# Seven half-size products for the first chunk of a two-block transformer kernel, with its input loaded by quadrants

## The chip, the core and the metric

One core of a Trainium2 chip runs one program. The metric is the device time of one execution in microseconds (us), median of several runs. The engines are TensorE (PE, with its weight loads as PEld), VectorE (DVE), ScalarE (ACT), GpSimd (POOL) and SyncE (SP). SP, ACT and POOL also issue DMAs: those of SP go to queue q1, those of ACT to q10, those of POOL to q0, and all three queues are served by the same 16 DMA engines.

## The reference

The input is x, 512 tokens of 2048 features, in f32. A first block projects x with w_in, cut by columns into attention queries and keys, an index branch, a gate and a state-space branch, and mixes, projects and normalizes. A second block does the same with other mixers and ends in a mixture of 32 experts. Only the start matters here:

```python
def first_block(x, w_in, w_out, conv_w, conv_b, ...):
    ...
    proj = h @ w_in[layer]
    ...
    o_ssd = _ssd_mixer(xbc, z_ssd, dt_raw, conv_w[layer], conv_b[layer], ...)
def second_block(x, c, w_mod, b_mod, mod_layer, ...):
    mod_shared = jax.nn.silu(c) @ w_mod + b_mod
```

The first 2048 computed columns of `h @ w_in` are the `xbc` part (columns 4688 to 6735), which goes through a convolution over time. `silu(c) @ w_mod` is a matrix-vector product with a 2048 x 12288 matrix. It doesn't depend on x, and its results are wanted only in the second block.

## The kernel before

All matrix work of the projections is cut into 27 chunks of 512 output columns (one is narrower). Chunks 0 to 3 are the four quarters of `xbc`, chunk 4 (`small`) has 96 columns, chunks 5 and 6 are `z`, and so on. The weights of a chunk come in four quarters (h, n): h is the half of the contraction (8 of 16 tiles of 128 features), n the half of the 512 columns. A quarter is 1 MB, and its runs in memory are 256 floats, 1 KB. Four slots in the region RW hold four quarters. SP walks the list of quarters in the order of use and waits on the semaphore `slot_free` before it overwrites a slot.

The input x lies transposed in RX: `X[:, kt, t]` is feature tile kt and token t. Before the change ACT issues its first two pieces (feature tiles 0 to 3 and 4 to 7, 1 MB each, whole rows of 512 tokens), and SP the rest (tiles 8 to 15, 2 MB) between its weight loads. Semaphores `x_first`, `x_part` and `x_landed` tell of the three; `x_first` also counts the first 512 KB of weights.

Chunks of the list `FAST` are computed as seven products of half size in place of eight (Winograd's form of Strassen's method), by `project_seven`. The left factor is x cut into quadrants: A11 (tokens 0 to 255, features 0 to 1023), A12 (the same tokens, later features), A21 and A22 (tokens 256 to 511). The right factor is the four weight quarters B11, B12, B21, B22. The products in the order of execution, with their left factor and what the right one needs, are:

- M1 = A11 with B11
- M5 = S1 with B12 - B11, where S1 = A21 + A22
- M2 = A12 with B21 (added onto M1 in its bank)
- M3 = S4 with B22 (added onto M5), where S4 = A12 - S2 and S2 = S1 - A11
- M6 = S2, M7 = S3 (= A11 - A21), M4 = A22, with further sums of the weight quarters

Each product is 16 matmuls of 256 columns, and each f32 matmul stands in the trace as two records, so a product is 32 records. DVE makes the sums: `sum_left` (S1, S2, S4, S3, in the region RM, used again by all the `xbc` chunks), `first_sum` (B12 - B11), `other_sums` (the later three), and `combine`, which adds the products up and frees their banks. ACT copies M1 and M5 out of their banks.

Chunk 0 is not in `FAST`: `project_first` computes it as 64 plain matmuls of 512 columns, quarter by quarter. DVE meanwhile makes `sum_left(1)` and the sum for chunk 1.

The product with `w_mod` is done on DVE in 96 steps (`mod_steps`): POOL loads 1 MB of `w_mod` into a ring of two slots in RG (it waits on `x_landed` before the first, then on `mod_used`), and DVE multiplies by one value of silu(c) per partition and adds. `MODS_AT` says after which of the 16 sixteenths (kt) of a chunk such a step stands. Nine steps stand ahead of chunk 1 (`MODS_AFTER_SUMS`, `MODS_AFTER_FIRST`), and 24 ahead of chunk 5. After the 16th, PE sums over partitions (`mod_sum`), and DVE takes the result (`mod_take`) at the place that `MODSUM_AT` gives.

Between chunks 0 and 1 PE turns a small table (`pack`), which waits for 22 small loads of SP. DVE then runs the convolution of the finished chunk in `work(c)`. PE claims a bank for each product and waits there until DVE or ACT have freed it; `other_pair` alternates the banks between chunks that follow each other in `FAST`.

## Time and profile before

| what | value |
|---|---|
| time, median of 3 runs | 1990.54 us (1987.9 to 1991.35) |
| the profiled execution | 1994.43 us, of which the span is 1992.7 us |
| PE busy | 1840.9 us, 92% of the span |
| DVE busy | 1112.3 us, 56% |
| ACT, POOL busy | 321.4 us, 180.4 us |
| DMA | 448.42 MB, mean 225 GB/s |

PE is busy nearly all the time until the routing of the second block (about 1440 us); behind that come the experts, whose weights arrive at some 400 GB/s. The span counts from the first to the last instruction; the execution's own time is 1.7 us longer.

### The profile page before, as it was taken

How to read it: one execution, taken by the hardware profiler on the slowest of the kernel's cores; microseconds unless marked ns; L12 is line 12 of the kernel's file. 1: busy time of each engine (PE TensorE's matmuls, PEld its weight loads, DVE VectorE, ACT ScalarE, POOL GpSimd, SP SyncE). 2: the span in 40 equal slices, each digit the busy share in tenths (PEclk: the TensorE clock that was granted, in tenths of full speed). 3: DMA queues.
4: the chain of work that ended last, by engine and by line, in shares of the span. 5: the costliest groups of instructions: out<-in, count | busy, mean ns of one | idle time of the engine just before them, and what ended most of it. 6: DMA issues, size and time to landing. Idle time of an engine off the chain costs nothing.

```text
span 1992.7 us, 24068 instructions
## 1 busy us (share of the span) xinstructions
PE 1840.9 (92%) x9846; PEld 1425.9 (72%) x9846; DVE 1112.3 (56%) x1582; ACT 321.4 (16%) x607; POOL 180.4 (9%) x190
## 2 busy tenths in 40 slices
PE   8999999999999999999999999999959987788776
PEld 3788988888688788788888888868845554444443
DVE  3776677643688777767785754655463322232222
ACT  0111221221311232000241112411310000000000
POOL 0000041000000000000000000000002211111211
PEclk9999999999999999999999999999969999999999
DMA  9554532222223556568555751054299999999996
GB/s 349 184 186 154 178 122 75 79 65 84 85 85 127 192 188 242 210 232 299 185 183 201 252 192 64 22 206 169 107 376 400 409 403 403 415 404 402 413 418 242
DMA packets 153228, 448.42 MB, mean 225 GB/s; under 512 B 19446, under 2 KB 118108, under 8 KB 126748
## 3 DMA queue, kind: packets, MB, share of 16 engines
q1 hardware_dynamic: 122012, 305.92, 40.3%
q0 software_dynamic: 24288, 118.32, 17.1%
q10 hardware_dynamic: 6816, 22.60, 3.1%
q8 instruction: 81, 1.33, 0.3%
q14 instruction: 31, 0.25, 0.0%
HBM read 440.42 MB, written 26.28 MB: 234 GB/s over the span
## 4 chain that ended last, share of the span: by engine, by line
PE 38%; DMA 20%; DVE 3%; issue 1%; ACT 0%; POOL 0%; DVEq 0%; POOLq 0%; SPq 0%; ACTq 0%
PE bank L1184 20%; DMA RW<-in_gate_up 9%; PE bank L1213 7%; PE bank L1380 3%; DMA RA<-xn_d,dt_ 3%; DMA RX<-in_gate_up 2%; DMA RG<-in_down 2%; DMA RM<-in_down 2%; PE bank L1391 2%; PE bank L1121 1%; DMA out<-RA,dt_ 1%; PE bank L934 1%; DVE RG L1996 1%; PE bank L1007 1%; DMA RG<-in_w_mod 1%
## 5 line engine op out<-in xcount | busy, mean ns | idle before, releaser
L1184 PE MATMUL bank<-RW,RX 128*128 128x256 f32 x1792 | 404.0, 383 | 4.8 <-PE bank L1184 2.1
L1184 PEld LDWEIGHTS bank<-RW,RX 128*128 128x128 f32 x1792 | 341.7, 192 | 61.4 <-issue 14.8
L1996 DVE SCALAR_TENSOR_TENSOR RG<-RG,ccol 128x2048 f32<-128x2048 f32 x90 | 211.6, 2352 | 91.9 <-DMA RG<-in_w_mod 85.0
L1987 DVE TENSOR_TENSOR RW<-RW 128x2048 f32<-128x2048 f32 (+1 forms) x84 | 188.3, 2247 | 90.9 <-PE bank L1184 65.1
L1184 PE MATMUL bank<-RW,RM 128*128 128x256 f32 x1056 | 236.6, 380 | 1.5 <-PE bank L1184 1.2
L1184 PEld LDWEIGHTS bank<-RW,RM 128*128 128x128 f32 x1056 | 199.6, 190 | 32.1 <-issue 5.5
L2978 DVE TENSOR_TENSOR RA<-RA,bank 128x128 f32<-128x128 f32 x34 | 9.8, 288 | 282.8 <-ACT RA L1956 282.6
L1451 ACT ACTIVATE RA<-bank 128x512 f32<-128x512 f32 (+3 forms) x155 | 79.0, 538 | 539.6 <-PE bank L1184 273.3
L852 POOL DMA_DIRECT2D RG<-in_w_mod x96 | 51.3, 534 | 986.5 <-DVE RG L1996 598.9
L1184 PE MATMUL bank<-RX,RW 128*128 128x256 f32 x544 | 122.3, 379 | 0.3 <-PE bank L1184 0.3
L1184 PEld LDWEIGHTS bank<-RX,RW 128*128 128x128 f32 x544 | 102.2, 190 | 15.0 <-issue 1.6
L1380 PE MATMUL bank<-RW,RG 128*64 128x256 f32 x768 | 88.5, 386 | 22.3 <-DMA RW<-in_gate_up 22.3
L1380 PE MATMUL bank<-RX,RG 128*64 128x256 f32 x768 | 88.8, 387 | 17.6 <-DMA RX<-in_gate_up 14.9
L1380 PEld LDWEIGHTS bank<-RW,RG 128*64 128x64 f32 x768 | 58.6, 139 | 56.5 <-issue 21.8
L1380 PEld LDWEIGHTS bank<-RX,RG 128*64 128x64 f32 x768 | 57.9, 139 | 52.1 <-issue 15.5
L874 POOL DMA_INDIRECT out<-RA,dt_ x34 | 54.3, 1598 | 411.9 <-DVE RA L2984 299.1
L1953 ACT ACTIVATE RA<-bank 128x256 f32<-128x256 f32 x34 | 13.1, 384 | 480.7 <-PE bank L1380 480.7
L1213 PE MATMUL bank<-RW,RM 128*128 128x256 f32 x384 | 84.1, 380 | 0.6 <-PE bank L1184 0.6
L1184 PE MATMUL bank<-RM,RW 128*128 128x256 f32 x384 | 84.1, 379 | 0.0
L1213 PEld LDWEIGHTS bank<-RW,RM 128*128 128x128 f32 x384 | 72.6, 190 | 12.0 <-issue 2.4
L1184 PEld LDWEIGHTS bank<-RM,RW 128*128 128x128 f32 x384 | 72.9, 190 | 10.7 <-issue 0.8
L2984 DVE SCALAR_TENSOR_TENSOR RA<-bank,RA 128x512 f32<-128x512 f32 x68 | 47.9, 746 | 47.1 <-PE bank L1391 47.1
(295 smaller groups left out, 2328.7 us busy)
## 6 DMA issues: line engine op xcount, KB each, us to landing
RG<-in_w_mod POOLq DMA_DIRECT2D x96, 1024.0 KB, 5.5
RW<-in_w_in SPq DMA_DIRECT2D x71, 1024.0 KB, 5.4
RX<-in_gate_up SPq DMA_DIRECT2D x22, 2048.0 KB, 42.1
RW<-in_gate_up SPq DMA_DIRECT2D x22, 2048.0 KB, 41.0
RG<-in_down SPq DMA_DIRECT2D x11, 2048.0 KB, 42.2
RM<-in_down SPq DMA_DIRECT2D x11, 2048.0 KB, 41.0
RM<-in_gate_up SPq DMA_DIRECT2D x10, 2048.0 KB, 42.4
RH<-in_gate_up SPq DMA_DIRECT2D x10, 2048.0 KB, 43.4
```

Of the source, the lines that this page charges most:

```text
L852: pool.dma_start(mring[:, s % 2, :], wm[:, kt, v * D:(v + 1) * D]).then_inc(mod_landed[s % 2], 16)
L874: pool.indirect_dma_start(out=out_rows, out_offset=bass.IndirectOffsetOnAxis(ap=index, axis=0), in_=yb[w], in_offset=None, bounds_check=2 ...
L934: ins = nc.tensor.transpose(bk[0:src.shape[1], n * P:n * P + src.shape[0]], src, ident[0:src.shape[0], 0:src.shape[0]])
L1007: nc.tensor.matmul(bk[:, (jj - j) * P:n], C["neg_from"] if jj == j else C["neg_ones"], tri(SPall, jj), start=False, stop=False, skip_group ...
L1184: ins = nc.tensor.matmul(bk[:, part], x, y, start=name not in ("M2", "M3") and k + j == 0, stop=k == half - 1, skip_group_check=True)
L1213: ins = nc.tensor.matmul(bk[:, 256 * n:256 * n + 256], act[:, ka, j * P:(j + 1) * P], quarter(c, q)[:, k, :], start=q == (0, 0) and k == 0 ...
L1380: ins = nc.tensor.matmul(ps[2][lo:lo + 64, 0:256], xgT[u][:, j, h, :], w[:, j, :], start=h + j == 0, stop=h + j == 8)
L1391: ins = nc.tensor.matmul(ps[4 + n][64 * half:64 * half + 64, :], hb[u][:, m, :], wd[:, 1024 * half + n * 512:1024 * half + (n + 1) * 512], ...
L1451: st.do(nc.scalar.activation(dst, src, func, **kw), s, v)
L1987: st.do(v.tensor_tensor(dst, x, y, op), s, n)
L1996: st.do(v.scalar_tensor_tensor(out=dst, in0=x, scalar=sc, in1=y, op0=op0, op1=op1), s, n)
L2984: ins = v.scalar_tensor_tensor(out=yb[u][:, part], in0=ps[4 + n][:, :], scalar=weight, in1=gate2[:, part], op0=ALU.mult, op1=ALU.mult)
```

## The change

Chunk 0 joins `FAST` and runs through `project_seven`; `project_first` goes. Since `other_pair` alternates along `FAST`, chunks 1 to 3 swap their pairs of banks. The input is loaded by ACT alone, in four pieces that follow the order of the products: A11 in two halves (512 KB each), then the later tokens A21 and A22 together (2 MB, new semaphore `x_later_tokens`), then A12 (1 MB, `x_landed`). Every run in memory is now 256 floats, 1 KB. DVE starts with `sum_first_input`, which interleaves the left sums with chunk 0's first weight sum. The nine steps ahead of chunk 1 move: six into chunk 0, one more each into chunks 1, 2 and 3. `mod_take(0)` moves from kt 10 to kt 14 of chunk 2, and the table `pack` is taken after chunk 0.

```diff
-        FAST_X, FAST_OUT = [1, 2, 3] + list(range(first["z"], first["za"] + 2)), [first["out"] + n for n in range(3)]
+        FAST_X, FAST_OUT = [0, 1, 2, 3] + list(range(first["z"], first["za"] + 2)), [first["out"] + n for n in range(3)]
...
-        MODS_AFTER_SUMS, MODS_AFTER_FIRST, MODS_AHEAD_OF_ROWS, MODS_BEHIND_ROWS = 7, 2, 2, 2
-        MODS_AT = {(c, kt): 1 for c, steps in ((1, (7, 8, 9, 10, 12)), (2, (7, 8, 10, 12)), (3, (7, 8, 9, 10, 12, 13)),
+        MODS_AHEAD_OF_ROWS, MODS_BEHIND_ROWS = 2, 2
+        MODS_AT = {(c, kt): 1 for c, steps in ((0, (6, 7, 8, 9, 10, 12)), (1, (7, 8, 9, 10, 12, 13)), (2, (7, 8, 10, 12, 15)), (3, (7, 8, 9, 10, 11, 12, 13)),
...
-                if n == 2:
-                    sp.dma_start(X[:, 8:KD, :], a["xt"][:, 8:KD, :]).then_inc(x_landed, 16)
...
-                    if name in ("M1", "M2", "M3"):
+                    if (c, name) == (0, "M1"):
+                        pe.wait_ge(sem("x_first"), 32)
+                    elif name in ("M1", "M2", "M3"):
                         s, count = load_of[c, q]
                         pe.wait_ge(w_landed[s], count)
+                    if (c, name) == (0, "M2"):
+                        pe.wait_ge(x_landed, 16)
...
+                        if (c, name, k) == (0, "M1", 4):
+                            s, count = load_of[c, q]
+                            pe.wait_ge(sem("x_part"), 16)
+                            pe.wait_ge(w_landed[s], count)
...
-            act.dma_start(X[:, 0:4, :], a["xt"][:, 0:4, :]).then_inc(sem("x_first"), 16)
-            act.dma_start(X[:, 4:8, :], a["xt"][:, 4:8, :]).then_inc(sem("x_part"), 16)
+            act.dma_start(X[:, 0:4, 0:256], a["xt"][:, 0:4, 0:256]).then_inc(sem("x_first"), 16)
+            act.dma_start(X[:, 4:8, 0:256], a["xt"][:, 4:8, 0:256]).then_inc(sem("x_part"), 16)
+            act.dma_start(X[:, :, 256:S], a["xt"][:, :, 256:S]).then_inc(sem("x_later_tokens"), 16)
+            act.dma_start(X[:, 8:KD, 0:256], a["xt"][:, 8:KD, 0:256]).then_inc(x_landed, 16)
...
+                    if c == 0:
+                        copy_product(c, "M1", raw(c, 0, 1))
+                        copy_product(c, "M5", raw(c, 1, 1))
...
+            def sum_first_input():
+
+                dve.wait_ge(sem("x_later_tokens"), 16)
+                tt_(left(0, "S1"), left(0, "A21"), left(0, "A22"), ALU.add, sem("left_sums"))
+                dve.wait_ge(sem("x_first"), 32)
+                first_sum(0)
+                dve.wait_ge(sem("x_part"), 16)
+                dve.wait_ge(sem("left_sums"), 1)
+                tt_(left(0, "S2"), left(0, "S1"), left(0, "A11"), ALU.subtract, sem("left_sums"))
+                dve.wait_ge(x_landed, 16)
+                st.settle()
+                sum_left_rest(0)
+                dve.wait_ge(sem("csil_ready"), 1)
```

PE's first instructions before the change (RX is x, RM holds the left sums, RW the weights; the first row is chunk 0, the second the table `pack`, then M1, M5, M2 and the next three products of chunk 1):

```order
L1153 MATMUL bank<-RX,RW 128x512 x64
L934 MATMUL bank<-cst,packrow 128x102
L1184 MATMUL bank<-RX,RW 128x256 x16
L1184 MATMUL bank<-RM,RW 128x256 x16
L1184 MATMUL bank<-RX,RW 128x256 x16
L1184 MATMUL bank<-RM,RW 128x256 x48
```

The same place after it, with the number of the bank (M1, M5, M2, M3, M6, M7, M4 of chunk 0, `pack`, and the first two products of chunk 1):

```order
L1166 MATMUL bank0<-RX,RW 128x256 x16
L1166 MATMUL bank1<-RM,RW 128x256 x16
L1166 MATMUL bank0<-RX,RW 128x256 x16
L1166 MATMUL bank1<-RM,RW 128x256 x16
L1166 MATMUL bank2<-RM,RW 128x256 x16
L1166 MATMUL bank3<-RM,RW 128x256 x16
L1166 MATMUL bank0<-RX,RW 128x256 x16
L932 MATMUL bank4<-cst,packrow 128x102
L1166 MATMUL bank2<-RX,RW 128x256 x16
L1166 MATMUL bank3<-RM,RW 128x256 x16
```

Before, the matmuls of chunk 0 read x and weights alone; now the second product reads RM, so it stands behind DVE's sums, and chunk 1 begins in bank 2. DVE's first instructions before, with the semaphores that each waits for (four left sums, then steps of the product with `w_mod`):

```order
L1987 TENSOR_TENSOR RM<-RX 128x2048 [waits x_landed,x_part,x_first]
L1987 TENSOR_TENSOR RM<-RM,RX 128x2048 [waits left_sums]
L1987 TENSOR_TENSOR RM<-RX,RM 128x2048 [waits left_sums]
L1987 TENSOR_TENSOR RM<-RX 128x2048
L1991 TENSOR_SCALAR RG<-RG,ccol 128x2048 [waits mod_landed0,csil_ready]
L1996 SCALAR_TENSOR_TENSOR RG<-RG,ccol 128x2048 [waits mod_used,mod_landed1]
```

DVE's first instructions after, down to the first of chunk 0's later weight sums:

```order
L1972 TENSOR_TENSOR RM<-RX 128x2048 [waits x_later_tokens]
L1972 TENSOR_TENSOR RW<-RW 128x2048 [waits w_landed1,w_landed0,x_first]
L1972 TENSOR_TENSOR RM<-RM,RX 128x2048 [waits left_sums,x_part]
L1972 TENSOR_TENSOR RM<-RX,RM 128x2048 [waits left_sums,x_landed]
L1972 TENSOR_TENSOR RM<-RX 128x2048
L1972 TENSOR_TENSOR RW<-RW 128x2048 [waits bank_full1,right_sums,w_landed3,csil_ready]
```

And the end of chunk 0 on DVE after the change, from the addition of M6 (`combine`) to the addition of M4:

```order
L1972 TENSOR_TENSOR RA<-RA,bank 128x2x256 [waits bank_full2,bank_free0]
L1981 SCALAR_TENSOR_TENSOR RG<-RG,ccol 128x2048 [waits bank_free2,mod_landed1]
L1972 TENSOR_TENSOR RA<-RA,bank 128x2x256 [waits bank_full3,bank_free2]
L1972 TENSOR_TENSOR RA<-RA,bank 128x2x256 [waits bank_full1]
L1972 TENSOR_TENSOR RA<-RA 128x2x256 [waits bank_free1,bank_free3]
L1972 TENSOR_TENSOR RW<-RW 128x2048 [waits w_landed1,w_landed3]
L1972 TENSOR_TENSOR RA<-RA,bank 128x2x256 [waits bank_full0]
```

The first weight sum of chunk 0 stands second now, behind S1. The modulation steps (`RG<-RG,ccol`) moved behind chunk 0's weight sums, and chunk 1's first sum (the `RW<-RW` row) stands behind all six of them.

## Rows read from the trace of the kernel before

**Rows 1.** The page: the span, and PE's busy tenths in 40 slices.

```profile
span 1992.7 us, 24068 instructions
PE   8999999999999999999999999999959987788776
```

**Rows 2.** Timeline of PE, 0 to 250 us: start, length, instruction, count, idle before.

```profile
9.93 43.62 PE L1153 MATMUL bank<-RX,RW 128*128 128x512 f32 x96 [9.93 <-DMA RW<-in_w_in]
53.70 13.97 PE L1153 MATMUL bank<-RX,RW 128*128 128x512 f32 x32
67.97 0.28 PE L934 MATMUL bank<-cst,packrow 102*128 102x102 f32 x1 [0.30 <-PE bank L1153]
68.09 7.14 PE L1184 MATMUL bank<-RX,RW 128*128 128x256 f32 x32
75.06 7.07 PE L1184 MATMUL bank<-RM,RW 128*128 128x256 f32 x32
...
88.88 20.88 PE L1184 MATMUL bank<-RM,RW 128*128 128x256 f32 x96
109.60 7.07 PE L1184 MATMUL bank<-RX,RW 128*128 128x256 f32 x32
...
220.97 14.43 PE L1116 MATMUL bank<-RW,RX 128*128 128x96 f32 x128
```

**Rows 3.** Timeline of PE's weight loads, 10 to 20 us, same columns.

```profile
11.80 0.34 PEld L1153 LDWEIGHTS bank<-RX,RW 128*128 128x128 f32 x1 [0.52 <-issue]
12.65 0.34 PEld L1153 LDWEIGHTS bank<-RX,RW 128*128 128x128 f32 x1 [0.52 <-issue]
...
15.19 0.19 PEld L1153 LDWEIGHTS bank<-RX,RW 128*128 128x128 f32 x1 [0.24 <-issue]
15.62 0.19 PEld L1153 LDWEIGHTS bank<-RX,RW 128*128 128x128 f32 x1 [0.24 <-issue]
```

**Rows 4.** DMA packets from 2 to 3 us.

```profile
DMA packets 19, 0.16 MB, mean 156 GB/s; under 512 B 0, under 2 KB 0, under 8 KB 0
```

**Rows 5.** DMA from 4 to 5 us: packets, MB, share of 16 engines by queue.

```profile
DMA packets 92, 0.42 MB, mean 417 GB/s; under 512 B 0, under 2 KB 47, under 8 KB 47
...
q10 hardware_dynamic: 45, 0.37, 86.9%
q1 hardware_dynamic: 47, 0.05, 13.5%
```

**Rows 6.** The same from 8 to 9 us, q10 alone.

```profile
q10 hardware_dynamic: 23, 0.06, 14.4%
```

**Rows 7.** The same from 12 to 13 us, where q1 has work alone.

```profile
DMA packets 342, 0.35 MB, mean 350 GB/s; under 512 B 0, under 2 KB 342, under 8 KB 342
...
q1 hardware_dynamic: 342, 0.35, 110.5%
```

**Rows 8.** Line 1454, the second piece of x: its issue, and issue to landing.

```profile
L1454 ACTq DMA_DIRECT2D RX<-in_xt x1: 448/448/448, 1.3 to 1.3; - x1
...
DMA to landing us min/median/max: 7.8/7.8/7.8
```

**Rows 9.** Timeline of DVE, 0 to 260 us.

```profile
19.73 2.29 DVE L1987 TENSOR_TENSOR RM<-RX 128x2048 f32<-128x2048 f32 x1 [19.73 <-DMA RX<-in_xt]
...
36.84 2.35 DVE L1996 SCALAR_TENSOR_TENSOR RG<-RG,ccol 128x2048 f32<-128x2048 f32 x1 [2.91 <-DMA RG<-in_w_mod]
...
214.08 2.35 DVE L1996 SCALAR_TENSOR_TENSOR RG<-RG,ccol 128x2048 f32<-128x2048 f32 x1
218.93 0.69 DVE L1987 TENSOR_TENSOR RA<-RA,bank 128x512 f32<-128x512 f32 x1 [2.49 <-PE bank L1184]
```

**Rows 10.** PE and the granted clock (PEclk) in later stretches with pauses.

```profile
core 0: us, PE busy (x) PEld busy (x) DVE busy (x) ACT busy (x) POOL busy (x), PEclk, DMA share, GB/s
...
1450.00:1460.00 10.00, 3.37 (x15) 3.30 (x16) 6.65 (x29) 0.20 (x1) 0.00 (x0) 0.50 1.00 426
...
1480.00:1490.00 10.00, 9.12 (x80) 7.17 (x78) 2.30 (x9) 1.95 (x3) 0.00 (x0) 1.00 0.98 397
```

**Rows 11.** Timeline of PE behind a pause at 801 us.

```profile
801.41 8.83 PE L1184 MATMUL bank<-RW,RX 128*128 128x256 f32 x32 [2.04 <-issue]
```

**Rows 12.** Line 852, the loads of w_mod in 0 to 120 us: issue to landing.

```profile
DMA to landing us min/median/max: 5.0/7.3/10.9
```

More of the change, by code:

```diff
@@ L475, in program @@
         MODS_AT.update({(18, 15): 4})
-        MODS_BEFORE_Z = MODS_AFTER_SUMS + MODS_AFTER_FIRST + sum(n for (c, _), n in MODS_AT.items() if c < Z_AT)
-        MODSUM_AT = {(2, 10): 0, (12, 12): 1, (14, 11): 2, (16, 11): 3, (19, 2): 4}
+        MODS_BEFORE_Z = sum(n for (c, _), n in MODS_AT.items() if c < Z_AT)
+        MODSUM_AT = {(2, 14): 0, (12, 12): 1, (14, 11): 2, (16, 11): 3, (19, 2): 4}
         MODSUM_TILE = {}
@@ L1136, in project @@
                     beside(c, kt)
-            def project_first():
-                banks = [claim(("P", 0, j)) for j in range(4)]
-                for q in quarters(0):
-                    h, n = q
-                    s, count = load_of[0, q]
-                    pe.wait_ge(*((w_landed[s], count) if h or n else (sem("x_first"), 32)))
-                    for k in range(8):
-                        kt = 8 * h + k
-                        if n == 0 and kt == 4:
-                            pe.wait_ge(sem("x_part"), 16)
-                            pe.wait_ge(w_landed[s], count)
-                        if n == 0 and kt == 8:
-                            pe.wait_ge(x_landed, 16)
-                        for j in (2 * n, 2 * n + 1):
-                            ins = nc.tensor.matmul(banks[j][:, :], quarter(0, q)[:, k, (j % 2) * P:(j % 2 + 1) * P], X[:, kt, :], start=kt == 0, stop=kt == KD - 1)
-                            if kt == KD - 1:
-                                full(ins, ("P", 0, j))
-                        if k == 7 and kt < KD - 1:
-                            ins.then_inc(slot_free, 1)
-                    if h == 1:
-                        pe.wait_ge(*last[0])
-                        pe.sem_inc(slot_free, 1)
             def project_seven(c):
@@ L1318, in stage @@
                         project_seven(c)
-                    elif c == 0:
-                        project_first()
                     else:
@@ L2365, in out_last, with take_pack @@
                 take_hidden(3)
[L2367 to L2379 removed]
+            def sum_first_input():
[10 more added lines that the diff above has]
+                dve.wait_ge(sem("csil_ready"), 1)
+            def take_pack():
+                dve.wait_ge(sem("const_landed"), 16)
+                dve.wait_ge(small_landed, 16 * N_SMALL)
+                st.do(v.tensor_copy(pack[:, 0:102], filled(dve, "pack")[:, 0:102]), *freed("pack"))
+                st.settle()
+                ts(pack[:, 102:103], pack[:, 96:97], float(DH) ** -0.5, None, ALU.mult)
+                st.settle()
+            sum_first_input()
             def rotate(view, cos, sin, heads, half):
@@ L2815, in stage @@
                         mod_steps(MODS_AT.get((c, kt), 0))
-                    if c and c + 1 in FAST:
+                    if c + 1 in FAST:
                         first_sum(c + 1)
@@ L2830, in stage @@
                     elif chunks[c][0] == "xbc":
+                        if c == 0:
+                            take_pack()
                         work(c)
```

13 lines of the change are left out of this document (removed).

## The prediction

> **What bounds the kernel now.** I read the page first: PE's row of slices is full (9) from the second slice to the thirtieth [rows 1], so whatever is saved or lost on PE at the start moves everything behind it. Then the timeline of PE at the start [rows 2]. PE waits 9.93 us for its first weights; chunk 0 then runs in 128 records without a break and ends at 53.70 + 13.97 = 67.67. The weight loads show two speeds [rows 3]: 12.65 - 11.80 = 0.85 us from one to the next at first, 15.62 - 15.19 = 0.43 later. The chip starts at the lower of the two levels (1.2 GHz) and goes to 2.4 GHz near 14.3 us. At 0.43 the 128 records are 55.0 us; the rest of 57.7 is the slow start. So before the change PE is the bound from 9.93 on, and no transfer is late after it.
>
> The third view is DMA traffic by queue in single microseconds. At 4 to 5 us both queues have work: q10 (x) moves 45 packets and 0.37 MB, q1 (weights) 47 packets and 0.05 MB [rows 5]. The queues take turns packet by packet, and x has packets of 8 KB against 1 KB, so x gets 0.37 of 0.42 MB. That is why the weights, not x, are last at 9.93 us. Where q1 is alone with 1 KB packets, 342 of them and 0.35 MB go in a microsecond [rows 7], against 0.42 MB in the mix.
>
> **The change, part by part.**
>
> *Work removed.* A product of 32 records starts 75.06 - 68.09 = 6.97 us after the one before it, and later ones every (109.60 - 88.88) / 3 = 6.91 us [rows 2]. Seven are 48.4 us, against 55.0 for the plain form at the same clock: 6.6 us less PE work. It is a gain only if the operands are there.
>
> *When M1 can start.* M1 needs 0.5 MB of x and 0.5 MB of weights, both now in 1 KB packets, that share evenly. q10 has moved 0.16 MB by 3.0 us [rows 4]. From there each queue gets half of about 0.345 MB/us (the 350 GB/s of [rows 7], a little rounded down). The weights (0.52 MB) are through at 3.0 + 3.0 = 6.0. Landing comes later than the last byte: the second piece of x is issued at 1.3 and lands 7.8 later, at 9.1 [rows 8], and q10's last 0.06 MB goes early in 8 to 9 us [rows 6], so 0.8 us. M1 starts near 6.8 us, 3.1 earlier than now. It runs at the low clock for about 4.4 us (9.93 to 14.3 in the run before), so some 9.1 us in all, and is done near 15.9.
>
> *When M5 can start.* M5 needs S1, thus A21 and A22, that is the first 3 MB (3.15 MB) of q10. The remaining 2.99 MB at 0.1725 MB/us take 17.3 us: 20.3, landed at 21.1. Then DVE makes S1 (2.29 us [rows 9]) and behind it B12 - B11 (B12 is there by then: q1 needs 2.2 MB, 15.7 us, plus landing). With 0.1 us between them M5 starts at 21.1 + 4.7 = 25.8. PE stands idle from 15.9 to 25.8, about 10 us.
>
> *The clock again.* In stretches where PE pauses this long the granted clock is 0.50 (1.2 GHz), and it is 1.00 again only after PE has worked for a while [rows 10]. Behind a pause of 2.04 us, 32 records took 8.83 us in place of 7.07: 1.8 us more [rows 2, 11]. The slow start before cost 2.6 with its ends. I take 2.0 us for M5.
>
> *The rest of chunk 0.* From the start of M5 to the end of M4, chunk 1 takes 109.60 + 7.07 - 75.06 = 41.6 us [rows 2]. Chunk 0 ends at 25.8 + 41.6 + 2.0 = 69.4, against 67.67: **+1.7 us**. Set side by side: 6.6 less work and 3.1 of earlier start, 9.7 together, against 9.9 of idle PE and 2.0 of slow clock (the last half of a microsecond is the ends of the slow start, counted in the old 57.7). M2 needs A12 (all 4.19 MB of q10: (4.19 - 0.16) / 0.1725 = 23.4, landed at 27.2) and starts near 34.7; M3 needs S4 and B22, in by 30, and starts near 41.6. Both are covered by M5. The weight sums for M6 and M7 need M5 and M2 ended, 2 x 2.3 and 2.3 us, with 13.8 us of PE work in front: covered.
>
> *Modulation steps.* All 24 steps still stand ahead of chunk 5. They cost DVE 2.35 us each and wait for a load of 5.0 to 10.9, mostly 7.3 us [rows 9, 12]. In chunk 0 they begin behind the last weight sum, near 44. Queued behind six of them is chunk 1's `first_sum`, for which chunk 1's M5 waits. Two steps are loaded already (47.6), and two more fit in each round of about 7.3 + 2.4 us, so the sixth ends near 67.6; the additions of `combine` behind it (2.0) and `first_sum` 2.3 bring it to about 72.0. Chunk 1's M5 stands at 69.4 + 0.4 + 7.0 = 76.8. Cost nothing, with 4.8 us of cover. M1 of chunk 1 wants the bank of M6 freed, which stands ahead of the sixth step: covered as well.
>
> *Chunk 3 to 4.* Chunk 3 has seven steps now, and its last product lies in bank 2, where `small` has its third group. Before, the last step ran from 214.08 to 216.43, and the last `combine` at 218.93 followed PE [rows 9]. One step more behind `combine`'s three additions (2.0 us) ends at 218.5 + 2.35 = 220.9 if its load lands in 5.6 us, and the last `combine` at 221.6; PE asks for the bank at 220.97 + 2 x 0.225 = 221.4 [rows 2]. **+0.2**, up to 0.9 at a landing of 7.3 us; I take 0.3. DVE runs 2 to 3 us later there, but what it owes to chunk 5 (the sum wanted by M5 of chunk 5 at about 243, due at 240) holds.
>
> *Edits at nothing.* The small loads of SP start later, behind weights in place of x, and are wanted only at the end of chunk 0, near 69. The loads of `w_mod` start at `x_landed`, 27 instead of 19.6 us; their first user now comes at 44. SP's quarters for chunk 1 are released at M6, M7 and M4, as in every later chunk, where this costs PE no wait.
>
> **Sum.** +1.7 + 0.3 = +2.0 us, made on the profiled execution (1994.43 us, 3.9 above the median of the runs; a difference, so it carries over): 1990.54 + 2.0 = 1992.5.
>
> **A rule against the row.** The Trainium skill's page "DMA: Bandwidth & Descriptors", section "Specifications", says that transfers run at line rate from 512 B on, with a fabric ceiling of 435 GB/s. By an estimate from that page the 1 KB packets of x would cost nothing: 5.98 MB at 435 GB/s are 13.7 us, M5 would start at 22.2, 3.6 us sooner, and the sum would be -1.6. The trace has 350 GB/s for 1 KB packets on one queue; two queues of them at once no row shows, so I keep the row.
>
> **The rivals.**
> 1. *The forecast:* PE idles some 10 us in front of M5. M5 at 23.8 to 27.5, result 0 to +3.7. Chance 0.60.
> 2. *Small packets cost nothing:* the two queues together keep the 0.42 MB/us of the mix [rows 5]. x's 3 MB are in at 3.0 + 14.2 + 0.8 = 18.0, M5 at 22.7, result -1.1: 1989.4. For it: both queues would give the engines more to overlap. Against: [rows 7]. With the clock kept up, 2.0 less, -3.1. This is the result of the page's line-rate rule, too. Chance 0.15.
> 3. *The other side, slower:* two streams of 1 KB interfere. Packets of 1 KB take 1.105 x 16 / 342 = 52 ns each and overlap a little [rows 7]; without overlap 309 go in a microsecond, 0.317 MB, and M5 starts at 27.4 (+3.6). It decides from 0.31 MB/us down, where M5 is later than 27.8; at 0.28 MB/us M5 is at 29.9 and the result +6.1, 1996.6. Chance 0.15.
> 4. *DVE becomes late:* `first_sum` of chunk 1 has 4.8 us of cover in the sum above. If each of the four waited loads takes 10.9 in place of 7.3 [rows 12], two rounds are 7.2 longer and PE waits 2.4 in chunk 1: 1994.9; with further steps late in chunks 1 to 3 it passes +4. Chance 0.05.
> 5. *The whole saving arrives:* M5's operands come in time, 6.6 us less, 1984. It takes M5 before 19.8 for a result under -4. Even with all 5.24 MB that M5 needs moved first, at 0.42 MB/us from 2.5 us on, they are in at 15.0 and landed at 15.8; only if S1 is already made by then is M5 at 18.2, else at 20.4. Chance 0.05.
>
> **How the numbers follow.** A measurement of this kernel can tell about 0.2% (4 us) from no change. Rivals 1 and 2 lie within it (0.75); 3 and 4 make slower 0.19, 5 and a remainder faster 0.06. The range goes from rival 2 with the clock kept up (1987.4) to rival 3 (1996.6), rounded; rival 1 alone is 1990.5 to 1994.2.
>
> **What would show it.** In the profile after: M1 starts near 7 and ends near 16; q10 and q1 move equal MB in each microsecond from 3 to 15; the second piece of DVE's work starts at 23.4; M5 starts at 25.8 with weight loads at 0.34 us for its first part; the `pack` matmul stands at about 69.7 instead of 67.97; `small` starts near 223. The forecast is wrong if the queues don't share evenly or the joint rate isn't 0.345, if the clock stays up over the pause, or if PE waits anywhere in chunks 1 to 4.

## The result, and the profile after

| kernel | median, us | runs | ratio to before, 95% interval |
|---|---|---|---|
| before | 1989.38 (1987.9 to 1992.32) | 6 | |
| changed | 1996.66 (1995.48 to 1998.11) | 6 | 1.0034 [1.0024, 1.0044] |

The changed kernel is slower by 7.3 us by the medians, 0.34% by the ratio. The forecast was 1992.5 (+2.0) with a range of 1987.5 to 1997.0: the time lies in the range, close to its upper end, and it lies outside the 0.2% that I called "same". The profiled execution of the changed kernel took 1996.68 us. That of before took 1994.43, which is 5 us above its median, so the two spans hide most of the difference, and the traces have to be compared stretch by stretch.

The page of the changed kernel, as in [rows 1]; the third row is the granted clock in tenths:

```profile
span 1995.0 us, 24285 instructions
PE   6999999999999999899999999999959998788776
PEclk8999999999999999999999999999969999999999
```

Timeline of PE in the changed kernel, 0 to 75 us and the first product behind chunk 3, the counterpart of [rows 2]:

```profile
6.84 8.68 PE L1166 MATMUL bank<-RX,RW 128*128 128x256 f32 x32 [6.84 <-DMA RW<-in_w_in]
25.97 9.34 PE L1166 MATMUL bank<-RM,RW 128*128 128x256 f32 x32 [10.45 <-DVE RW L1972]
35.14 7.07 PE L1166 MATMUL bank<-RX,RW 128*128 128x256 f32 x32
42.05 20.88 PE L1166 MATMUL bank<-RM,RW 128*128 128x256 f32 x96
62.77 7.07 PE L1166 MATMUL bank<-RX,RW 128*128 128x256 f32 x32
70.14 0.28 PE L932 MATMUL bank<-cst,packrow 102*128 102x102 f32 x1 [0.30 <-PE bank L1166]
...
223.15 14.43 PE L1114 MATMUL bank<-RW,RX 128*128 128x96 f32 x128
```

M1 starts at 6.84 and is done at 15.52; then PE idles 10.45 us until DVE's sum for M5 is there. M5 takes 9.34 us in place of 7.07, and the table `pack` stands at 70.14, 2.17 later than the 67.97 of [rows 2]. `small` starts at 223.15 against 220.97, still 2.18 later. So chunk 0 costs 2.2 us, and in this execution chunks 1 to 3 add nothing.

DMA of the changed kernel in 12 to 13 us, by queue, to set beside [rows 7]:

```profile
DMA packets 343, 0.35 MB, mean 351 GB/s; under 512 B 0, under 2 KB 343, under 8 KB 343
q10 hardware_dynamic: 170, 0.17, 55.5%
q1 hardware_dynamic: 173, 0.18, 55.4%
```

The queues of x (q10) and of the weights (q1) share evenly, and together they move 351 GB/s, what q1 moved alone before. DVE's timeline (compare [rows 9]) shows the pieces arrive:

```profile
21.33 2.29 DVE L1972 TENSOR_TENSOR RM<-RX 128x2048 f32<-128x2048 f32 x1 [21.33 <-DMA RX<-in_xt]
23.54 2.28 DVE L1972 TENSOR_TENSOR RW<-RW 128x2048 f32<-128x2048 f32 x1
...
67.17 2.28 DVE L1972 TENSOR_TENSOR RW<-RW 128x2048 f32<-128x2048 f32 x1
```

S1 waits for the later tokens until 21.33; the weight sum behind it ends at 25.82, and M5 starts 0.15 later. The last row is chunk 1's first weight sum, done at 69.45; chunk 1's M5 wants it near 77.3. PE and the granted clock in the changed kernel (columns as in [rows 10]; PEclk 0.50 is the 1.2 GHz level, 1.00 the 2.4 GHz level):

```profile
20.00:26.00 6.00, 0.03 (x1) 0.06 (x1) 4.67 (x3) 0.00 (x0) 0.00 (x0) 0.51 1.10 349
26.00:32.00 6.00, 6.00 (x18) 4.92 (x19) 5.89 (x3) 0.00 (x0) 1.30 (x2) 0.63 1.12 314
32.00:38.00 6.00, 6.00 (x30) 5.28 (x29) 3.08 (x3) 0.60 (x1) 0.00 (x0) 1.00 0.76 263
```

PE had idled; the clock is at the lower level when M5 starts, and back at the upper one by 32 us. That is the 2.27 us of M5.

**The other five microseconds.** Nothing in the first 250 us explains them. Further on, PE has short pauses in both kernels, mainly near 665, 801, 835 and 937 us. The last three lie in the output projection of the first block (chunks 14 to 17, whose weights come as `RW<-in_w_out`). The one at 801 stands in front of M5 of chunk 14, where PE waits for DVE's S1 as it does in chunk 0. In the changed kernel it looks like this, to set beside [rows 11]:

```profile
792.28 7.14 PE bank L1166 x32
799.43 3.00 issue
802.43 7.66 PE bank L1166 x28
```

(This is the chain of waits: start, length, what.) The pause is 3.00 us instead of 2.04. DVE's timeline names the late one, before and then after:

```profile
786.41 2.35 DVE L1996 SCALAR_TENSOR_TENSOR RG<-RG,ccol 128x2048 f32<-128x2048 f32 x1 [5.70 <-DMA RG<-in_w_mod]
```

```profile
786.88 2.35 DVE L1981 SCALAR_TENSOR_TENSOR RG<-RG,ccol 128x2048 f32<-128x2048 f32 x1 [6.11 <-DMA RG<-in_w_mod]
792.25 2.35 DVE L1981 SCALAR_TENSOR_TENSOR RG<-RG,ccol 128x2048 f32<-128x2048 f32 x1 [0.65 <-DMA RG<-in_w_mod]
```

DVE waits for `w_mod` for 5.70 us before, for 6.11 + 0.65 = 6.76 after, and PE's pause is 3.7 to 3.8 us shorter than that sum in both (2.04; 3.00), as it is in every other trace below. The slowest of these loads between 690 and 800 us takes 10.5 us before and 12.3 after. DMA of the changed kernel, 776 to 790 us:

```profile
q10 hardware_dynamic: 356, 2.65, 45.9%
q0 software_dynamic: 284, 2.08, 35.9%
q1 hardware_dynamic: 1003, 1.01, 20.7%
q8 instruction: 1, 0.02, 0.5%
...
RG<-in_w_mod POOLq DMA_DIRECT2D x3, 1024.0 KB, 10.7
RH<-in_x ACTq DMA_DIRECT2D x2, 1024.0 KB, 11.6
RW<-in_w_out SPq DMA_DIRECT2D x1, 1024.0 KB, 20.1
```

All three queues are busy here, and there is a fourth, q8, that brings code: 81 packets of 16 KB in the whole program. (A second code queue, q14, has 32 smaller ones, none of them between 766 and 804 us in this trace or in that of before.) One packet of q8 falls into this stretch. In the kernel before none does; its packet comes at 773 us, ahead of the stretch. The same queue in 781 to 782 us of the changed kernel, and in 773 to 774 us of the kernel before:

```profile
q8 instruction: 1, 0.02, 6.7%
```

```profile
q8 instruction: 1, 0.02, 5.9%
```

The change makes PE's program 193 instructions longer ahead of chunk 1, three quarters of a packet. (A packet is 256 instructions of PE here: where 192 are added below, the packets at 773 and 804 us come some 20 us earlier, at 752 and 784, and where 64 are added to these, they stand at 773 and 804 again.) So PE reaches the end of a packet at other places of the work. This gave the theory that most of the experiments test: a code packet among the slow loads of `w_mod` makes them land later.

### The profile page after: what moved, and what is told of

It is laid out like the page before. It is cut to its first block, busy times and chain, and to the rows that moved or that the text cites. A ratio compares the mean times of both kernels' runs of the same rounds, so it can differ in the third digit from the quotient of the medians.

```text
span 1995.0 us, 24285 instructions
## 1 busy us (share of the span) xinstructions
PE 1838.8 (92%) x9942; PEld 1447.0 (73%) x9942; DVE 1124.2 (56%) x1591; ACT 320.4 (16%) x606; POOL 180.1 (9%) x190
## 4 chain that ended last, share of the span: by engine, by line
PE 38%; DMA 20%; DVE 3%; issue 1%; ACT 0%; POOL 0%; DVEq 0%; POOLq 0%; SPq 0%; ACTq 0%
PE bank L1166 20%; DMA RW<-in_gate_up 11%; PE bank L1195 7%; DMA RG<-in_down 5%; DMA RA<-xn_d,dt_ 2%; PE bank L1360 2%; DMA out<-RA,dt_ 2%; PE bank L1371 2%; PE bank L1119 1%; PE bank L932 1%; DVE RG L1981 1%; PE bank L1005 1%; DMA RG<-in_w_mod 1%; PE bank L1015 0%; PE bank L994 0%
## 5 line engine op out<-in xcount | busy, mean ns | idle before, releaser
L1972 DVE TENSOR_TENSOR RW<-RW 128x2048 f32<-128x2048 f32 (+1 forms) x88 | 197.4, 2248 | 92.4 <-PE bank L1166 69.2
L1431 ACT ACTIVATE RA<-bank 128x512 f32<-128x512 f32 (+4 forms) x154 | 78.4, 537 | 508.0 <-PE bank L1166 295.8
L1166 PE MATMUL bank<-RX,RW 128*128 128x256 f32 x640 | 145.4, 382 | 7.1 <-DMA RW<-in_w_in 6.8
L1166 PEld LDWEIGHTS bank<-RX,RW 128*128 128x128 f32 x640 | 121.3, 192 | 25.5 <-DMA RW<-in_w_in 6.8
L1166 PE MATMUL bank<-RM,RW 128*128 128x256 f32 x512 | 114.1, 384 | 10.4 <-DVE RW L1972 10.4
L1166 PEld LDWEIGHTS bank<-RM,RW 128*128 128x128 f32 x512 | 98.8, 193 | 24.6 <-issue 10.8
L1972 DVE TENSOR_TENSOR RA<-RA,bank 128x512 f32<-128x512 f32 (+1 forms) x75 | 47.6, 651 | 50.4 <-PE bank L1166 46.8
```

What stands on the lines that cost most here:

```text
L1166: ins = nc.tensor.matmul(bk[:, part], x, y, start=name not in ("M2", "M3") and k + j == 0, stop=k == half - 1, skip_group_check=True)
L1431: st.do(nc.scalar.activation(dst, src, func, **kw), s, v)
L1972: st.do(v.tensor_tensor(dst, x, y, op), s, n)
```

## Experiments

**The same programs again.** Both kernels were run once more, unchanged.

> The kernel before, unchanged, for a second profile and as the measure of noise. In the profiles of before and after, chunk 0 accounts for 2.2 us, but the medians differ by 7.3 us (1989.38 and 1996.66), and the profiled execution of before took 1994.43, 5.1 above its own median. Theory A (that profile was one of the slow ones of its kind, by the phase of pauses or transfers in the expert stage): this profile has a span of 1986 to 1990, the first 1460 us agree with the first profile within 1 us, and the difference lies in the experts. Theory B (the true difference is 2 us and the times drifted): ratio to before 1.000, and after_again comes out at +2.

> The changed kernel, unchanged. Theory A: +5 to +9 us again, with pack at 70.1 us and some 5 us more in a later stage than a fast profile of before shows. Theory B: +1 to +3 us.

Measured: before 1991.12 us, ratio 1.0011 [1.0000, 1.0023]; changed 1996.86, ratio 1.0035 [1.0024, 1.0047]. The 7 us of the change are real, and the same program against itself can read 0.1%: a difference of 2 us below is no finding. The new profile of before is 5.6 us shorter than the first. I had expected the difference in the experts, behind 1460 us, and that was wrong: it is there by 1449 us, all of it from 665 us on, and the rest is equally long in both. In the new one the pause at 801 us is 1.31, with no slow clock behind it, and the next two are shorter too. Here is its row, which in the first profile had 8.83 us behind a pause of 2.04 [rows 11]:

```profile
799.38 7.14 PE L1184 MATMUL bank<-RW,RX 128*128 128x256 f32 x32 [1.31 <-issue]
```

**The modulation steps alone.** The kernel before with the new `MODS_AT`; chunk 0 and the loads of x stay as they were.

```diff
-        MODS_AFTER_SUMS, MODS_AFTER_FIRST, MODS_AHEAD_OF_ROWS, MODS_BEHIND_ROWS = 7, 2, 2, 2
+        MODS_AHEAD_OF_ROWS, MODS_BEHIND_ROWS = 2, 2
-        MODSUM_AT = {(2, 10): 0, (12, 12): 1, (14, 11): 2, (16, 11): 3, (19, 2): 4}
+        MODSUM_AT = {(2, 14): 0, (12, 12): 1, (14, 11): 2, (16, 11): 3, (19, 2): 4}
```

> The kernel before with only the modulation steps (and the table pack on DVE) where the change puts them: chunk 0 is still 64 plain matmuls and x still comes in whole rows. Theory 1 (all of the loss is chunk 0's waits and something that follows from its 2 us shift): 0 us, pack matmul at 67.97 us. Rival 2 (the moved steps and their loads cost later, in chunks 1 to 4 or in what DVE reaches late): +3 to +5 us here.

Measured 1991.12 us, ratio 1.0006 [0.9996, 1.0015]. `pack` stands at 67.80, the pause at 801 us is 1.49. The moved steps cost nothing that the median can show (1.2 us, with an interval from -0.8 to 3.0); the rival's 3 to 5 us are out. The trace does show one small cost, that PE waits 0.42 us for a bank of `small`.

**x in whole rows.** The changed kernel, but ACT loads x in three pieces of whole rows (8 KB packets in place of 1 KB).

```diff
-            act.dma_start(X[:, 0:4, 0:256], a["xt"][:, 0:4, 0:256]).then_inc(sem("x_first"), 16)
-            act.dma_start(X[:, 4:8, 0:256], a["xt"][:, 4:8, 0:256]).then_inc(sem("x_part"), 16)
-            act.dma_start(X[:, :, 256:S], a["xt"][:, :, 256:S]).then_inc(sem("x_later_tokens"), 16)
-            act.dma_start(X[:, 8:KD, 0:256], a["xt"][:, 8:KD, 0:256]).then_inc(x_landed, 16)
+            act.dma_start(X[:, 0:4, :], a["xt"][:, 0:4, :]).then_inc(sem("x_first"), 16)
+            act.dma_start(X[:, 4:8, :], a["xt"][:, 4:8, :]).then_inc(sem("x_part"), 16)
+            act.dma_start(X[:, 8:KD, :], a["xt"][:, 8:KD, :]).then_inc(x_landed, 16)
...
-                dve.wait_ge(sem("x_later_tokens"), 16)
+                dve.wait_ge(sem("x_part"), 16)
+                dve.wait_ge(x_landed, 16)
```

The last three lines are DVE's: S1 now waits for the whole of x.

> The changed kernel, but x is loaded in whole rows (packets of 8 and 16 KB) in three pieces, 4, 4 and 8 feature tiles, all by ACT; everything else as changed. Theory 1 (chunk 0 is bound by how the two queues share the engines, by packets): x is complete at about 14 us, the weights of M1 land at about 14 and those of M5 at 19.4, M5 starts at 21.8 to 23, PE has no pause between M1 and M5 and keeps its clock, and chunk 0 ends at about 64.7 (70.0 in the changed kernel): -5 us against the changed kernel, so +2 against before if its measured +7 holds, -3 if the profile's +2.3 does. Rival (the sharing doesn't matter, bytes are bytes): M5 near 25, 0 to -1 us against the changed kernel.

Measured 1992.74 us, ratio 1.0010 [1.0000, 1.0021], 4 us less than the changed kernel. Timeline of PE:

```profile
14.80 8.82 PE L1166 MATMUL bank<-RX,RW 128*128 128x256 f32 x32 [14.80 <-DMA RW<-in_w_in]
23.46 7.07 PE L1166 MATMUL bank<-RM,RW 128*128 128x256 f32 x32
...
65.37 0.28 PE L932 MATMUL bank<-cst,packrow 102*128 102x102 f32 x1 [0.30 <-PE bank L1166]
```

With the large packets x is in at 14.54 (S1 starts then), and now the weights are last: M1 starts 8 us later, but there is no pause behind it, and M5 starts 2.5 us earlier than in the changed kernel. `pack` stands at 65.37, 2.6 earlier than before the change. So seven products do gain, if x comes first and in large packets. But the median doesn't show these 2.6 us: the pause at 799.95 us is 3.09, as in the changed kernel, and the pauses behind it take the gain back.

**Shifting the code.** Semaphore increments are instructions of PE that move its code without changing the work. 192 of them went to the head of the kernel before; 64 (so that 193 + 64 make a whole packet) into the pause between M1 and M5 of the changed kernel, and 64 to the head of the kernel with whole rows, where PE waits for its weights.

```diff
# the kernel before; in the one with whole rows range(64)
+            for _ in range(192):
+                pe.sem_inc(sem("pad"), 1)
             stage(0)
# the changed kernel
+                    if (c, name) == (0, "M5"):
+                        for _ in range(64):
+                            pe.sem_inc(sem("pad"), 1)
```

> The kernel before, with 192 increments of an unused semaphore at the head of PE's program, where PE waits 9.9 us for its first weights anyway; nothing else is changed. PE's program is as much longer as in the changed kernel (193 instructions of 64 bytes), so the 16 KB packets of its code (queue q8) come at the same shifted places. Theory C (about half of the measured loss is this shift: a code packet falls into the two slow loads of w_mod near 776 us, the pause of PE near 801 us grows from 1.3 to 2.0 up to 3.0 us and costs the clock behind it): the q8 packet is seen near 781 in place of 773 us, the slowest load takes 12.3 in place of 10.5 us, pause 3.0 us, time +3 to +4 us against the kernel before (ratio 1.0015 to 1.002). Rival (the later pause comes from the 2 us shift of everything or from DVE's order): pause under 2.1 us, time 0.

> The changed kernel with 64 increments of an unused semaphore on PE between M1 and M5 of chunk 0, where PE waits; 193 + 64 is one more than the 256 instructions of a code packet, so the packets return to the places that they have before the change. Theory C: the q8 packet is back near 775.8 us (773.6 + 2.2), the slowest load takes 10.5 us, the pause near 803 us is 1.3 to 2.0 us, time 3 to 4 us under the changed kernel, and 2.2 to 4 over the kernel before. Rival: pause 3.0 us and no gain.

> The changed kernel with x in whole rows (the run e4) and the 64 increments at the head of PE's program. Theory C with theory 1: chunk 0 ends 2.6 us earlier than before the change, as in e4, and the pause near 798 us is 1.3 to 2.0 us: 2 to 4 us under e4, and 0 to 3 us faster than the kernel before. Rival: as e4.

The first one failed as a test of the median: 2011.31 us. Its PE starts only at 30.23 us, since the increments take 0.15 us each and not the next to nothing that I had expected:

```profile
30.23 42.27 PE L1153 MATMUL bank<-RX,RW 128*128 128x512 f32 x92 [30.23 <-issue]
```

By the ratio, 1.0116 [1.0094, 1.0138], it is 23.1 us slower; `pack` is 20.8 late, and the 2.3 left are well within the interval. Its trace does show what was expected, in part: the packet at 803 us, which without the late start would be 782, a slowest load of 12.0 us and a pause of 2.65 in place of 3.0. The other two came out as the theory of the code packets said, with somewhat more than forecast: 1992.58 us, ratio 1.0011 [1.0000, 1.0022], 4.1 less than the changed kernel, and 1987.07 us, ratio 0.9987 [0.9976, 0.9998], 5.7 less than the kernel with whole rows and below the kernel before. (By the ratios, each to its own runs of before, the gains are 4.7 and 4.6 us, give or take 3.) Timeline of PE in the two, changed kernel with 64 increments first:

```profile
70.86 0.28 PE L932 MATMUL bank<-cst,packrow 102*128 102x102 f32 x1 [0.30 <-PE bank L1169]
...
226.04 14.09 PE L1114 MATMUL bank<-RW,RX 128*128 128x96 f32 x124 [1.58 <-DVE RA L1975]
...
805.01 7.14 PE L1169 MATMUL bank<-RW,RX 128*128 128x256 f32 x32 [1.15 <-issue]
```

```profile
66.05 0.28 PE L932 MATMUL bank<-cst,packrow 102*128 102x102 f32 x1 [0.30 <-PE bank L1166]
...
797.23 7.14 PE L1166 MATMUL bank<-RW,RX 128*128 128x256 f32 x32 [1.28 <-issue]
```

Chunk 0 ends no earlier in either (70.86 against 70.14; 66.05 against 65.37). The second row is `small` (chunk 4), which had to wait 1.58 us for a bank that DVE freed late. The gain is behind that: the pause has gone from 3.00 to 1.15 and from 3.09 to 1.28, and the 32 records behind it take 7.14 us, not 8.5 to 8.8.

**PE kept at work over the pause.** The changed kernel with 12 matmuls of 512 columns into a free bank between M1 and M5, whose results nobody reads, and 16 increments; its program is as long as that with 64 increments.

```diff
+                    if (c, name) == (0, "M5"):
+                        for _ in range(16):
+                            pe.sem_inc(sem("pad"), 1)
+                        for r in range(12):
+                            k = r % 4
+                            nc.tensor.matmul(ps[3][:, :].rearrange("p (n e) -> p n e", n=2), X[:, k, 0:P], quarter(0, (0, 0))[:, 2 * k:2 * k + 2, :], start=True, stop=True)
```

> The changed kernel with 12 matmuls of 512 columns (24 records, 10.3 us) between M1 and M5, into a bank that M7 overwrites later, and 16 increments, so that PE's program is as long as in the run with 64 increments. They compute nothing that is used. They fill the pause in front of M5. Forecast's step on the clock: M5's 32 records take 7.1 us in place of 9.3, pack stands at 67.9 to 68.1 in place of 70.1 us, and the time is 2.2 us under the run with 64 increments. Rival (the clock falls for another reason than the pause, or the matmuls delay M5 or DVE's sums): M5 still 9.3 us, 0.

Measured 1989.41 us, ratio 0.9999 [0.9986, 1.0012]. Timeline of PE:

```profile
16.86 10.46 PE L1149 MATMUL bank<-RW,RX 128*128 128x512 f32 x24
27.16 7.07 PE L1172 MATMUL bank<-RM,RW 128*128 128x256 f32 x32
...
69.06 0.28 PE L932 MATMUL bank<-cst,packrow 102*128 102x102 f32 x1 [0.30 <-PE bank L1172]
```

M5 starts 1.0 us later than with the increments alone (the matmuls end late), but takes 7.07 us and not 9.91: `pack` is 1.8 us earlier, though 1.0 later than I had forecast. The median is 3.2 us lower, by the ratios 2.4 give or take 3.4, so the gain is read from the rows and not from the time. The slow clock of M5 is a cost of its own, as the forecast had it.

**The code longer, in the kernel before.** To add the 192 instructions without the late start, 48 of chunk 0's 64 matmuls are issued as two of 256 columns. A second kernel has 64 increments at the head instead, a third both.

```diff
-                            ins = nc.tensor.matmul(banks[j][:, :], quarter(0, q)[:, k, (j % 2) * P:(j % 2 + 1) * P], X[:, kt, :], start=kt == 0, stop=kt == KD - 1)
+                            for cut in ((0, 256), (256, 512)) if 1 <= kt <= 12 else ((0, 512),):
+                                cols = slice(*cut)
+                                ins = nc.tensor.matmul(banks[j][:, cols], quarter(0, q)[:, k, (j % 2) * P:(j % 2 + 1) * P], X[:, kt, cols], start=kt == 0, stop=kt == KD - 1)
```

> The kernel before, but 48 of chunk 0's 64 matmuls of 512 columns are issued as two of 256 each (features kt 1 to 12). The arithmetic is the same; PE's program is 192 instructions longer ahead of chunk 1, almost exactly what the change adds (193), and nothing else of the change is made. It repeats the question of the 192 increments with instructions that cost no time: 256-column records stand 0.217 us apart, 512-column ones 0.43, so chunk 0 gets 0.3 to 0.6 us longer (pack at 68.3 to 68.6 in place of 67.97). Theory 'code packets': a q8 packet between 776 and 788 us, inside the two slow w_mod loads, a slowest load near 12 us, a pause of about 3 us at 801 and the slow clock behind it: +3 to +5 us on the median, 1993 to 1995, ratio 1.0015 to 1.0025. Rival 'the change of chunk 0 itself': no part of it is here, so +0.4 us, ratio 1.0002, and a pause of 1.3 to 2.0 us.

> The kernel before with 64 semaphore increments at the head of PE's program, while PE waits for its first weights (at 0.15 us each they end near 10.9 us, so PE may start up to 1.0 us late). Same padding as in the two kernels that it made faster, but here it moves the code packets away from where they did no harm: 64 instructions are 7 us of PE's work, so the packet at 773 comes near 766. Theory 'code packets': no packet within the slow loads either way, pause at 801 of 1.2 to 2.1 us, time +0.0 to +1.0, ratio 1.0000 to 1.0005. Rival 'padding helps wherever it stands' (by some other effect of a longer program): -4 us, ratio 0.998. Rival 'the increments themselves cost': over +1.5.

> The kernel of the 48 halved matmuls with the 64 increments at the head as well: 256 instructions more than before, a whole 16 KB packet, so that the packets fall where they fell before, only with the next contents. Theory 'code packets': the penalty of the 192 goes again; q8 packet near 773, pause 1.2 to 2.1 us, time that of before plus 0.3 for the halved matmuls and up to 1.0 for the start: 1990.5 to 1992, ratio 1.0002 to 1.0007, and 2 to 4 us less than with 192 alone although the program is longer. Rival 'length as such': at least as slow as with 192 alone, ratio 1.0015 or more.

Measured: 192 by halved matmuls 1992.88 us, ratio 1.0012 [1.0002, 1.0022], with `pack` at 68.95 (1.0 late, more than expected); 64 increments 1992.72, ratio 1.0014 [1.0006, 1.0023], `pack` at 68.99; both 1991.17, ratio 1.0006 [0.9997, 1.0016], `pack` at 68.44. The last came out as expected, pause of 1.68 us included. Padding as such doesn't make a kernel faster, which rules out that reading of the two runs above. But the 64 alone missed the forecast of at most 1.0005: they cost 2.8 us, of which 1.0 lies in chunk 0, and the packets don't explain the other 1.8 [0.2, 3.6]. In its trace the packet is far ahead of the slow loads, and the pause at 801 us is 1.95 all the same, with the slow clock behind it. The penalty expected of the 192, though, didn't come in full: by the ratio it is 2.4 us [0.4, 4.4], less 1.0 for the longer chunk 0, so 1.4 [-0.6, 3.4], and can't be told from nothing. Its profile shows half of the theory: the packet stands at 784 us, and the pause grows and the clock falls behind it, but the next pause is short.

```profile
800.99 8.80 PE L1186 MATMUL bank<-RW,RX 128*128 128x256 f32 x32 [2.52 <-issue]
```

**Both together.** The halved matmuls in the kernel with the moved modulation steps (both edits as above).

> The kernel with the moved modulation steps alone, plus the 48 halved matmuls in chunk 0 (PE's program 192 instructions longer). Each alone was measured: the moved steps +1.2 (ratio 1.0006), the longer program +2.4 (ratio 1.0012, of which 1.0 is the longer chunk 0). Their pauses near 801, 835 and 937 us add to 5.4 and 5.0 us, those of the changed kernel to 7.3. Theory 'the two together': once the moved steps and the longer program are both there, the pauses add to 7 us or more, the one at 801 is 3.0, and the ratio is 1.0025 to 1.0035 (+5 to +7 us). Rival 'they only add': +1.2 + 2.4 = +3.6 at most, ratio 1.0010 to 1.0018, pauses of 5 to 6.3 us. Rival 'chunk 0 as seven products or the order of x, by a way that reaches to 800 us': the pauses are as with the longer program alone, since neither is here; same numbers as the second.

Measured 1992.81 us, ratio 1.0021 [1.0009, 1.0032]. The pauses at 804, 837 and 937 us are 2.48, 1.59 and 1.44, 5.5 in sum and much as without the moved steps. They don't come to the 7.3 of the changed kernel. The ratio lies between what the two theories gave and fits either, but by the pauses the theory that the two edits need each other falls.

**All pauses side by side.** From the timelines of PE: where the code packet stands (to 1 us), how long before the end of the pause near 801 us that is, and the three pauses. The last column is rough (2 us of it can be chance): the measured median, less the 1989.6 us of all 113 runs of before, less what `pack` is late against 67.97 in the kernel's profile, so what is lost behind chunk 0.

| kernel | q8 at | ahead by | pauses near 801, 835, 937 | lost behind chunk 0 |
|---|---|---|---|---|
| before, first profile | 773 | 28 | 2.04, 2.74, 1.79 | -0.2 |
| before again | 772 | 27 | 1.31, 2.23, 1.34 | 1.2 |
| moved steps alone | 774 | 28 | 1.49, 2.13, 1.82 | 1.7 |
| 64 increments, before | 769 | 34 | 1.95, 2.55, 1.02 | 2.1 |
| halved matmuls and 64 | 773 | 28 | 1.68, 2.33, 2.17 | 1.1 |
| changed, 64 increments | 778 | 27 | 1.15, 1.86, 2.12 | 0.1 |
| changed, kept at work | 775 | 28 | 1.46, 2.01, 1.66 | -1.3 |
| whole rows, 64 increments | 770 | 27 | 1.28, 1.99, 1.46 | -0.6 |
| **changed** | 781 | 21 | 3.00, 2.10, 2.17 | 4.9 |
| **changed again** | 784 | 21 | 3.10, 2.12, 1.91 | 5.1 |
| **whole rows** | 779 | 21 | 3.09, 2.68, 2.64 | 5.7 |
| halved matmuls | 784 | 17 | 2.52, 1.28, 1.24 | 2.3 |
| moved steps and halved | 787 | 17 | 2.48, 1.59, 1.44 | 2.4 |
| 192 increments, before | 803 | 18 | 2.65, 1.48, 1.08 | 0.9 |

The pause at 801 us goes with the place of the packet: 1.15 to 2.04 where it is 27 us ahead or more, 3.0 to 3.1 at 21, 2.5 to 2.65 at 17 or 18, whatever else the kernel does. The halved matmuls put the packet 4 us from where the change puts it, so they weren't quite the test that I had meant them to be. The three rows at 21 us (two programs, one of them measured twice), and no other, lose 5 us.

The traces also say why 17 us is not 21. POOL issues the two slow loads of `w_mod` 3.8 us apart; here in the changed kernel, where the packet comes at 781 us, and then in the kernel before with halved matmuls, where it comes at 784:

```profile
776.12 0.53 POOL L850 DMA_DIRECT2D RG<-in_w_mod  x1 [6.46 <-DVE RG L1981]
779.91 0.53 POOL L850 DMA_DIRECT2D RG<-in_w_mod  x1 [3.26 <-DVE RG L1981]
```

```profile
775.16 0.53 POOL L852 DMA_DIRECT2D RG<-in_w_mod  x1 [6.46 <-DVE RG L1998]
778.95 0.53 POOL L852 DMA_DIRECT2D RG<-in_w_mod  x1 [3.26 <-DVE RG L1998]
```

The 14 traces fall into three groups. A load's time runs from its issue until DVE starts on it (first load) or until it lands (second load, the slowest between 690 and 800 us; 20 us later in the kernel that starts late).

| the code packet comes | traces | first load, us | second load, us | pause at 801 |
|---|---|---|---|---|
| ahead of both loads (27 us or more) | 8 | 9.4 to 10.4 | 10.4 to 11.1 | 1.15 to 2.04 |
| early in both (21 us) | 3 | 10.8 to 10.9 | 12.3 to 12.4 | 3.00 to 3.10 |
| near the end of the first, early in the second (17 or 18 us) | 3 | 9.5, 9.7, 10.3 | 11.8 to 12.0 | 2.48 to 2.65 |

So a load into which the packet falls early lands one to two microseconds late. An estimate of mine gives the lower end of that: the packet's share of 6.7% of the 16 engines for 1 us is 1.07 us of a single engine, and if a load is spread over all 16, it lands with the last of them. No view shows the engines one by one, so this stays an argument. The pauses near 2 us in the first group (2.04 and 1.95) belong to the two traces in which the first load took 10.3 to 10.4 us with no packet near it; its reason isn't known.

Where the 5 us lie can be read from one stretch, between two matmuls that all programs have, in the changed kernel:

```profile
739.01 0.70 PE L978 MATMUL bank<-RA 128*128 128x256 f32 x2 [1.11 <-DVE RM L2601]
...
1014.91 0.69 PE L932 MATMUL bank<-cst,RA 128*128 128x128 f32 x4 [1.50 <-DVE RX L1978]
```

It is 275.9 us here, and 275.3 and 275.9 in the other two traces of the middle group. The first group has 268.9 to 275.6 with a mean of 271.3, the third 270.7 to 271.1. The 275.6 is the first profile of before, so one trace by itself proves nothing; three out of three at 275 us and more, 4.4 above the mean of the eight, fits the medians.

## Why the prediction was right in part, and where it failed

**M1 and the sharing of the queues: right.** Forecast M1 from 6.8 to 15.9, M5 at 25.8; the profile has 6.84 to 15.52 and 25.97. The Trainium skill's page "DMA: Bandwidth & Descriptors", section "Specifications", puts line rate at 512 B and more. This trace disagrees: 351 GB/s with 1 KB packets on two queues, against 417 in the mix with 8 KB packets [rows 5]. This settles rivals 2 and 3: small packets do cost, and two streams of them don't interfere, at 351 GB/s against the 280 to 310 that rival 3 asked for. Rival 1, the forecast itself, had M5 at 23.8 to 27.5, and so it was, but it allowed only 0 to +3.7 us for the result. That the time still fell into the stated range, and just where rival 3 had put it, at 1996.6, is luck: nothing of rival 3 happened.

**The clock: right in kind, a little small.** I took 2.0 us for M5; it was 2.27, and the kernel kept at work shows the cost go. The term for chunk 0, +1.7, measured +2.2: 0.2 from the later M5 and 0.3 from the clock.

**DVE in chunk 1: right.** The sixth step was forecast to end near 67.6 and the weight sum near 72.0; the sixth ended at 65.45 and the weight sum at 69.45. Rival 4 had nothing to it in chunk 1.

**Chunk 3 to 4: about right, and never the same twice.** I added 0.3 us, up to 0.9, for a bank freed late. In the first profile of the changed kernel the wait didn't come: `small` is 2.18 late, as `pack` is. In the second one `small` takes 14.72 us in place of 14.43, the 0.3 of the forecast. The other kernels with moved steps lose 0.0 to 0.9 us here, and the one with 64 increments 1.8, the 1.58 in its row above and what goes with it; kernels with the old steps lose nothing. It is a real cost of the change that the first profile hides.

**Edits at nothing, and the sum: this step failed.** I wrote "a difference, so it carries over" of the sum, and looked for costs only where the change moves operations, in chunks 0 to 5. A longer program of PE stood in it at nothing, without a reason. Of the 7.3 us measured, 2.2 arise in chunk 0. Nearly all of the rest, 5 us, arises between 740 and 1015 us, in the output projection of the first block, where no operation was changed. Shown by runs: 64 more instructions of PE, which do nothing, take 4.1 us off the changed kernel and 5.7 off the one with whole rows, while they take nothing off the kernel before. Most of it is the pause at 801 us, which gets 1.8 us shorter, and the slow clock behind it (1.4 to 1.7). Shown by the profiles, in 14 of 14: the length of that pause, and the time of the slowest load of `w_mod` ahead of it, go with the place of the code packet. Argued only: that it is this packet that slows the loads (12.3 against 10.5 us). It stands among them on the same DMA engines, and holding one engine for 1.07 us would be over half of the delay by my estimate; the rest of it has no reason yet.

**What stays open.** The pause at 801 us and the clock behind it are 3.2 to 3.5 us, less than the 4 to 6 that the padding brings back; the remainder lies near 835 and 937 us, in the pauses and in the clock behind them. In the changed kernel's first profile the 10 us behind each of these have a granted clock of 0.83, in the second profile of before 1.00, but such differences also stand between executions of one program. With the packet at 17 us the pause is 0.5 us shorter than at 21 and the stretch from 740 to 1015 us is no longer than usual; why it is not in between isn't known. That lengthening the code of the kernel before makes it slower by itself was not shown: the measured case lost 1.4 us, with an interval that includes nothing. Nor do the packets account for what the 64 increments cost the kernel before behind chunk 0.

**The best version** is the one with x in whole rows and 64 idle instructions at the head of PE: 1987.07 us, 0.13% below the kernel before [0.02, 0.24] and 9.6 us below the changed one. It is the best of a dozen variants and its interval only just excludes nothing, so the gain over the kernel before is a weak finding. The 64 instructions are tuned to this very program; any edit of PE's code would ask for another number.

## What to carry to other kernels

Cutting an input into pieces in the order of use can lose more by small packets than it gains by the order (here `pack` came at 70.14 us with pieces and at 65.37 with whole rows): compare the bytes that the first two products need, at the rate of the packet size in the trace, before ordering them. In a kernel whose engine is full, ask of every edit that changes the length of a program where the code packets (queue q8) fall afterwards, and look for late loads far away among which they can matter; a sum over the edited stretch alone can miss more than it finds. And when two profiles of one program differ by 5 us, compare medians for the total and profiles only stretch by stretch.

## What the runs showed of the hardware

- Code comes over the same DMA engines, in packets of 16 KB, here 256 instructions of PE, 21 to 32 us apart around 780 us. One packet took 5.9 to 6.7% of the 16 engines for 1 us.
- A load of `w_mod` of 1 MB landed 10.4 to 11.1 us after its issue where the code packet came ahead of it, and 11.8 to 12.4 where the packet came early in it (8 and 6 traces).
- A semaphore increment on PE took 0.15 us when 192 stood in a row at the head of its program (PE started at 30.23 us in place of 9.93); 64 in a pause of 10 us were nearly hidden (M5 at 26.12 us in place of 25.97).
- Behind the pause at 801 us the 32 records of M5 took 8.5 to 8.8 us where it was 1.95 to 3.10 us long, and 7.14 where it was 1.15 to 1.68.
- ACT's fourth load (A12) was held in issue for 8.6 us while the three ahead of it were under way (row below, columns as in [rows 8]). It did no harm: A12 landed at 27.3, the forecast being 27.2.

```profile
L1436 ACTq DMA_DIRECT2D RX<-in_xt x1: 8622/8622/8622, 2.7 to 2.7; - x1
```
